# Writing the low half of each late weight slab over its raw weights, and splitting ten slabs ahead

## What was changed

Slabs from 64 (`S_HELD`, the thirteenth gate slab) on are handled in another way. The low part is written over the raw weights, in place. The two rings then both hold high parts, ten slabs in all, in turn. Splitting runs further ahead: `AHEAD` is s + 5 up to slab 59, grows by two a slab from there, and is s + 10 from slab 64 on. A raw place that holds such slabs is given back to the loads when TensorE has used the second of them, and no longer when it is split. The two latest raw places are used for other load numbers than before (`EXTRA_FROM`: loads 41 and 49, and no longer 46 and 51), each behind the same wait as before, `n_ready` and the last `yc_gated`.

```diff
@@ -145,8 +145,15 @@
 N_RAW = 3
 N_W = RING // 2
 
-EXTRA_FROM = ((S_V[0][3] + N_W) // 2 + N_RAW, (S_GATES + 6 + N_W) // 2 + N_RAW + 2, (S_CONV + N_W) // 2 + N_RAW + 5,
-              (S_WO + N_W) // 2 + N_RAW + 6)
+
+S_HELD = S_GATES + 12
+EXTRA_FROM = ((S_V[0][3] + N_W) // 2 + N_RAW, (S_GATES + 6 + N_W) // 2 + N_RAW + 2, S_ATTN // 2 + N_RAW + 4,
+              S_WO // 2 + N_RAW + 6)
+
+
+def AHEAD(s):
+    return min(s + RING, max(s + N_W, 2 * (s + N_W) - S_HELD)) if s + N_W >= S_HELD else s + N_W
+
 EXTRA_SLOTS = ((3, 4), (5, 6, 7), (8,), (9,))
 SLOT, LAST_IN_SLOT, LOAD_NUMBER = [], [], []
 _free = list(range(N_RAW))
...
@@ -207,7 +214,12 @@
         def sem(name):
             return ctx.enter_context(nc.semaphore(name))
 
-        raw = alloc("raw", [P, 2 * STAGE, GRANULE])
+        def alloc_both(name, shape, scope=ctx):
+            with ExitStack() as loading:
+                loaded = alloc(name, shape, F32, loading)
+            return loaded, alloc(name + "_lo", shape, F32R, scope)
+
+        raw, raw_lo = alloc_both("raw", [P, 2 * STAGE, GRANULE])
         w_hi = alloc("w_hi", [P, RING, GRANULE], F32R)
         w_lo = alloc("w_lo", [P, RING, GRANULE], F32R)
         vec = alloc("vec", [P, N_VEC])
...
@@ -406,22 +418,32 @@
         def flat(ap):
             return ap.rearrange("p a b -> p (a b)")
 
-        def raw_slot(d):
+        def raw_slot(d, lo=False):
             n = SLOT[d]
             if n < N_RAW:
-                return flat(raw[:, 4 * n:4 * n + 4, :])
+                return flat((raw, raw_lo)[lo][:, 4 * n:4 * n + 4, :])
             if n < N_RAW + 2:
-                return late_raw[:, n - N_RAW, :]
+                return (late_raw, late_lo)[lo][:, n - N_RAW, :]
             if n < N_RAW + 5:
-                return last_raw[:, n - N_RAW - 2, :]
-            return later_raw[:, :] if n == N_RAW + 5 else n_raw[:, :]
-
-        def raw_slab(s):
-            return raw_slot(s // 2)[:, s % 2 * SLAB:(s % 2 + 1) * SLAB]
+                return (last_raw, last_lo)[lo][:, n - N_RAW - 2, :]
+            return (later_raw, later_lo)[lo][:, :] if n == N_RAW + 5 else (n_raw, n_raw_lo)[lo][:, :]
+
+        def raw_slab(s, lo=False):
+            return raw_slot(s // 2, lo)[:, s % 2 * SLAB:(s % 2 + 1) * SLAB]
 
         def ring_slab(w, s):
             at = (G_END + 2 * s) % RING
             return flat(w[:, at:at + 2, :])
+
+        def hi_slab(s):
+            if s < S_HELD:
+                return ring_slab(w_hi, s)
+            n = (s - S_HELD) % RING
+            return ring_slab((w_hi, w_lo)[n % 2], S_HELD + n // 2)
+
+        def lo_slab(s):
+
+            return ring_slab(w_lo, s) if s < S_HELD else raw_slab(s, True)
 
         def staged(d, first, n, wide=GRANULE):
             at = STAGE * (d % 2) + first
@@ -510,7 +532,10 @@
 
                         sp.wait_ge(yc_gated, 4)
                     if LAST_IN_SLOT[d] is not None:
-                        sp.wait_ge(slab_split, 2 * LAST_IN_SLOT[d] + 2)
+                        if 2 * LAST_IN_SLOT[d] >= S_HELD:
+                            sp.wait_ge(slab_used, 2 * LAST_IN_SLOT[d] + 2)
+                        else:
+                            sp.wait_ge(slab_split, 2 * LAST_IN_SLOT[d] + 2)
                 sp.dma_start(raw_slot(d), w_slabs[N_LOADS + d]).then_inc(slab_loaded[SLOT[d]], 16)
                 if d == 2 * N_RAW:
@@ -576,7 +601,7 @@
                 return first, pe.matmul(dst, left[1], right[0], start=False, stop=stop)
 
             def weights(s, cols):
-                return ring_slab(w_hi, s)[:, cols], ring_slab(w_lo, s)[:, cols]
+                return hi_slab(s)[:, cols], lo_slab(s)[:, cols]
 
             def cols(k, width=P):
                 return slice(k * width, (k + 1) * width)
@@ -1111,15 +1136,16 @@
                     act.wait_ge(slab_loaded[SLOT[d]], 16 * LOAD_NUMBER[d])
                     if s >= N_W:
 
-                        act.wait_ge(slab_used, s - N_W + 1)
+                        n = s - S_HELD
+                        act.wait_ge(slab_used, s - N_W + 1 if n < 0 else S_HELD - N_W + n // 2 + 1 if n < RING else s - RING + 1)
                     else:
                         act.wait_ge(granule_used, G_END + 2 * s + 2 - RING)
-                    a.activation(ring_slab(w_hi, s), raw_slab(s), ACT.Copy).then_inc(slab_rounded, 1)
+                    a.activation(hi_slab(s), raw_slab(s), ACT.Copy).then_inc(slab_rounded, 1)
                     done[0] = s + 1
 
             def at_slab(s):
 
-                split_until(s + N_W)
+                split_until(AHEAD(s))
 
             def square(n, i):
                 if i >= 2:
@@ -1418,12 +1444,11 @@
                 split_to(G_END)
                 for s in range(done[0], min(n, N_SLABS)):
                     dve.wait_ge(slab_rounded, s + 1)
-                    v.tensor_tensor(ring_slab(w_lo, s), raw_slab(s), ring_slab(w_hi, s).bitcast(F32),
-                                    ALU.subtract).then_inc(slab_split, 1)
+                    v.tensor_tensor(lo_slab(s), raw_slab(s), hi_slab(s).bitcast(F32), ALU.subtract).then_inc(slab_split, 1)
                     done[0] = s + 1
 
             def at_slab(s):
-                split_until(s + N_W)
+                split_until(AHEAD(s))
 
             def prep(n, d, gain):
```

More of the change, by code:

```diff
@@ L241, in build_block @@
             n_lo = alloc("n_lo", [P, KT, P], F32R, attention)
-            late_raw = alloc("late_raw", [P, 2, 2 * SLAB], F32, attention)
+            late_raw, late_lo = alloc_both("late_raw", [P, 2, 2 * SLAB], attention)
             alloc("attention_rest", [P, 2 * KT * TOKENS - KEYS - 2 * D_MODEL - 2 * SLOTS * P - 2 * KT * P - 4 * SLAB], F32,
@@ L256, in build_block @@
             alloc("a_place", [P, KEYS + 2 * D_MODEL + 2 * SLOTS * P - 4 * KT * P], F32, second)
-            n_raw = alloc("n_raw", [P, 2 * SLAB], F32, second)
+            n_raw, n_raw_lo = alloc_both("n_raw", [P, 2 * SLAB], second)
             alloc("attention_place", [P, 2 * KT * TOKENS - KEYS - 2 * D_MODEL - 2 * SLOTS * P - 2 * SLAB], F32, second)
@@ L261, in build_block @@
             alloc("x_own_place", [P, sum(BLOCKS) * SLOTS * P + D_MODEL - 2 * FT * P], F32, second)
-            later_raw = alloc("later_raw", [P, 2 * SLAB], F32, second)
+            later_raw, later_lo = alloc_both("later_raw", [P, 2 * SLAB], second)
         alloc("h_place", [P, 2 * KT * TOKENS + 24 * PART])
@@ L302, in build_block @@
             alloc("scores_place", [P, 2 * KT * CONV_EACH + KEYS + P - 3 * D_MODEL - 512], F32, last)
-            last_raw = alloc("last_raw", [P, 3, 2 * SLAB], F32, last)
+            last_raw, last_lo = alloc_both("last_raw", [P, 3, 2 * SLAB], last)
             gain_row = alloc("gain_row", [P, D_MODEL], F32, last)
```

## The program it belongs to

```python
x = x + 0.5 * swiglu_ffn(rmsnorm(x, ffn1_norm), w_gate, w_up, w_down)        # D_FF = 2816
h = rmsnorm(x, mix_norm)
u_conv, q, k, v, g_conv, g_attn = split(h @ w_in)
y_conv = conformer_conv(u_conv, ...)   # GLU, causal depthwise conv of 31 taps, LayerNorm, silu, @ conv_w_out
y_attn = dilated_attention(q, k, v) @ attn_w_out   # 3 groups of 4 heads, merged by their softmax denominators
x = x + (sigmoid(g_conv) * y_conv + sigmoid(g_attn) * y_attn) @ w_o
x = x + 0.5 * swiglu_ffn(rmsnorm(x, ffn2_norm), ffn2_w_gate, ffn2_w_up, ffn2_w_down)
return rmsnorm(x, final_norm)
```

## The kernel as it stood

| | |
|---|---|
| time, median of 3 runs (lowest to highest) | 858.93 us (858.71 to 860.44) |
| the profiled execution's own time | 858.09 us |
| its span on the slowest core (all cores 852.8 to 856.2) | 856.2 us |
| PE, DVE, ACT, POOL busy | 832.0, 669.6, 397.5, 35.3 us |
| PE on the chain that ended last | 89% |
| DVE on that chain | 6% |
| HBM read | 120.74 MB |
| granted TensorE clock of that core | 0.998 |

### Its profile

The page is one execution under the profiler, slowest core; times in us unless marked ns, Lnnn a source line. Parts: engine busy times, 40 slices in busy tenths (PEclk is TensorE's granted clock), DMA queues, the critical chain, the costliest instruction groups (busy, mean ns, idle before and its releaser), DMA issues.

```text
span 856.2 us, 12382 instructions; the slowest of 8 cores (852.8 to 856.2 us)
## 1 busy us (share of the span) xinstructions
PE 832.0 (97%) x4924; PEld 786.5 (92%) x4924; DVE 669.6 (78%) x975; ACT 397.5 (46%) x491; POOL 35.3 (4%) x32
## 2 busy tenths in 40 slices
PE   3999999999999999999999999999999999899997
PEld 3999999999999999999999989988997787888886
DVE  3989977756677677774776966967989987989996
ACT  4634333413323324431443344364223678688885
POOL 0000000000000000000000531100000003000000
PEclk9999999999999999999999999999999999999999
DMA  8220322411322322141124125457233498999990
GB/s 249 96 99 1 99 66 83 147 51 50 99 58 91 99 74 75 56 143 50 50 75 172 58 91 184 185 201 249 99 108 130 131 310 280 317 342 343 344 324 25
DMA packets 21256, 122.06 MB, mean 143 GB/s; under 512 B 2496, under 2 KB 2768, under 8 KB 9424
## 3 DMA queue, kind: packets, MB, share of 16 engines
q1 hardware_dynamic: 20304, 119.02, 41.4%
q10 hardware_dynamic: 720, 1.70, 0.7%
q0 software_dynamic: 176, 0.55, 0.3%
HBM read 120.74 MB, written 0.52 MB: 142 GB/s over the span
## 4 chain that ended last, share of the span: by engine, by line
PE 89%; DVE 6%; ACT 1%; DMA 1%; POOL 1%; issue 1%; DVEq 0%; ACTq 0%; POOLq 0%
PE ps L574 11%; PE ps L576 11%; PE ps L575 11%; PE ps L663 9%; PE ps L662 9%; PE ps L659 9%; PE ps L606 8%; PE ps L608 8%; PE ps L604 8%; DVE w_lo L1421 3%; PE ps L628 1%; DMA vec<-vecs 1%; POOL y L559 1%; PE ps L852 1%; PE ps L633 1%
## 5 line engine op out<-in xcount | busy, mean ns | idle before, releaser
L1103 ACT ACTIVATE w_hi<-raw 128x1024 fp32r<-128x1024 f32 (+2 forms) x112 | 101.3, 911 | 159.6 <-PE ps L604 63.9
L1412 DVE TENSOR_TENSOR w_lo<-raw,w_hi 128x1024 fp32r<-128x1024 f32 (+2 forms) x112 | 115.6, 1040 | 48.4 <-ACT w_hi L1103 47.6
L1117 ACT ACTIVATE w_hi<-raw 128x1024 fp32r<-128x1024 f32 x92 | 96.5, 1058 | 85.3 <-PE ps L574 81.1
L1421 DVE TENSOR_TENSOR w_lo<-raw,w_hi 128x1024 fp32r<-128x1024 f32 x92 | 112.2, 1237 | 24.2 <-ACT w_hi L1117 23.2
L606 PE MATMUL ps<-f_lo,w_hi 128*128 128x352 f32 x352 | 112.4, 322 | 0.0
L604 PE MATMUL ps<-f_hi,w_hi 128*128 128x352 f32 x352 | 112.1, 320 | 0.0
L663 PE MATMUL ps<-h_hi,w_lo 128*128 128x352 f32 x288 | 92.8, 322 | 0.0
L662 PE MATMUL ps<-h_lo,w_hi 128*128 128x352 f32 x288 | 92.8, 322 | 0.0
L659 PE MATMUL ps<-h_hi,w_hi 128*128 128x352 f32 x288 | 92.7, 322 | 0.0
L608 PE MATMUL ps<-f_hi,w_lo 128*128 128x352 f32 x352 | 84.9, 322 | 0.0
L574 PE MATMUL ps<-h_hi,w_hi 128*128 128x288 f32 (+2 forms) x224 | 72.3, 323 | 0.0
(11 more groups left out here) (219 smaller groups left out, 1758.7 us busy)
## 6 DMA issues: line engine op xcount, KB each, us to landing
raw<-w_slabs SPq DMA_DIRECT2D x61, 1024.0 KB, 6.1
last_raw<-w_slabs SPq DMA_DIRECT2D x14, 1024.0 KB, 13.8
raw<-w_slabs SPq DMA_DIRECT2D x18, 768.0 KB, 6.6
late_raw<-w_slabs SPq DMA_DIRECT2D x10, 1024.0 KB, 12.5
raw<-w_slabs SPq DMA_DIRECT2D x22, 256.0 KB, 5.1
later_raw<-w_slabs SPq DMA_DIRECT2D x4, 1024.0 KB, 14.1
n_raw<-w_slabs SPq DMA_DIRECT2D x3, 1024.0 KB, 12.8
x_t<-x_in ACTq DMA_DIRECT2D x4, 352.0 KB, 11.6
```

The costliest lines, as they stand in the source:

```text
L1103: a.activation(ringed(w_hi, first, n, wide), staged(d, at, n, wide), ACT.Copy).then_inc(granule_rounded, n)
L1412: v.tensor_tensor(ringed(w_lo, first, n, wide), staged(d, at, n, wide), ringed(w_hi, first, n, wide).bitcast(F32), ALU.subtract).then_inc( ...
L1421: v.tensor_tensor(ring_slab(w_lo, s), raw_slab(s), ring_slab(w_hi, s).bitcast(F32), ALU.subtract).then_inc(slab_split, 1)
```

## Expected

TensorE was taken to bound the kernel; 858.9 us plus 2.2 us for the LayerNorm chain made 861.1 us, and 0.4 us for late loads was added: 861.5 us predicted, range 858.3 to 866.5.

## On the chip

Slower: a run takes 1.3% more time than it did.

The changed kernel took 870.65 us (median of 4 runs, 869.12 to 871.13), the kernel before 859.09 us beside it (858.71 to 860.44): a ratio of 1.0127, 95% interval 1.0114 to 1.0140, or 11.6 us more. The profiled execution took 869.12 us, its slowest core (core 1) 867.2 us.

A forecast was written before the change was run, and what follows sets the result against it.

The forecast's parts named there:

- the LayerNorm chain: Between gate slabs 60 and 64, ScalarE rounds two slabs more ahead of the root, so a_lo comes about 2.2 us later.
- the late loads: Load 41 waits for n, DMA idles around 720 us, ScalarE waits for slabs ten ahead before m_hi or h2; 0.4 us.
- What the change could win: From 680 us on, at most TensorE's 4.5 us of waits for VectorE work between splits; expected to win none.
- the case that I made for a gain: VectorE fills its idle time before 720 us, waits for mix and m_lo (2.5 us) go: 856.4 us; faster 0.12.
- The turned weights: Last head's, on ScalarE: five more roundings may make them late, but that wait hides in front of a_lo.

## Looking back

### Why the prediction was wrong

I forecast 861.5 us (858.3 to 866.5) and a loss by a longer LayerNorm chain; it is 870.65 us, against 859.09 us before. The direction was right, and the LayerNorm chain and the late loads do carry the loss; both were priced far too low, the chain at 2.2 us where it cost about 5, the loads at 0.4 us where they cost about 6.

The main cause of the measured outcome is the lead of ten slabs in streams that work in order. With the lead put back to five slabs, and all the rest of the change left in, the kernel took 859.27 us, a ratio of 1.0006 to the kernel before (0.9997 to 1.0016). With ten slabs only up to slab 87 it lost 5.5 us, and ten slabs from there on as well cost the other 6.1 us. Ten slabs only from slab 88 on cost 4.6 us, but in another place: the build-up then put eight subtractions ahead of the first hidden row instead of five, TensorE waited 2.9 us for it, and no wait near the end was left. It is the failing of the first stretch again, extra splits ahead of something that TensorE needs.

**What the change could win.** I said that TensorE waits for only 4.5 us in the stretch, all behind work that VectorE does between two splits, and that at a steady lead each point of the stream does as many splits as before, so that nothing is won. That held but for 1.2 us: the waits for mix fell from 1.4 to 0.2 us, and the wait for m_lo grew from 1.1 to 1.4 us. It was not tested apart, and it drowned in the rest.

**The LayerNorm chain.** This chain ends in a_lo, the low part of the last attention output, for which TensorE waits. I forecast that two more roundings of 1.08 us ahead of the LayerNorm's root make the chain 2.2 us later. They did move the product of y by 1.9 us. This is the first step that failed, as a whole: I took GpSimd's 7.45 us as fixed, and it took 10.50 us, because VectorE now had seven subtractions beside it instead of four. Five subtractions of 128 x 768 added there in the kernel before, without any change of lead, made the same eight operations take 11.02 us and the kernel 4 us slower (1.0048, 1.0033 to 1.0063). And where the two extra roundings were moved behind the root, GpSimd started earlier and took 12.71 us, and TensorE still waited 6.2 us for a_lo. So the term was not the roundings but the end of VectorE's queue of splits: 722.1 us on the profiled core, against 715.6 us on the same core before, 1.1 us of which it was late already; that is 5.4 us, and up to the first hidden chunk the core lost 5.0 us. Five more splits by then, at 1.13 us each, make 5.7 us and would have given the size in advance. In the case that I made for a gain I had even counted VectorE's idle time ahead of 720 us, 4.9 us long, as free. It was the time in which GpSimd did six of its eight operations.

In the changed kernel and in the one with the roundings moved, GpSimd's operations beside back-to-back subtractions mostly took 3.45 to 3.62 us each, about three subtractions (1.14 us apart), and those with VectorE idle 0.44 us. The Trainium skill, "SBUF — State Buffer", section "🔬 SBUF: two separate sides", says that a VectorE operation with two inputs in SBUF and a GpSimd operation that reads SBUF exclude each other for a whole instruction, by an exclusive lock. The trace agrees that they exclude each other, in that most of these operations took about eight times their own time; that one operation waited out about three subtractions is read from the trace.

**The turned weights.** I expected them late and hidden in front of a_lo. TensorE waited 0.8 us for them, and without that it would have waited as much longer for the same a_lo. Right.

**The loads.** I forecast that load 41, now behind n_lo, would leave the DMA engines idle near 720 us, and that ScalarE would then wait for slabs ten ahead with needed work behind. Both happened: the load queue waited 14.0 us for n_lo, and ScalarE 26.2 us for loads. The step that failed is its size, 0.4 us in the sum. I took it for most likely nothing; it was 5.1 us between the first and the last turned hidden chunk on the profiled core (76.3 us from the one to the other against 71.2; 1.0 us of it was there at a lead of five too), and 6.1 us in the time, by the kernel that kept ten slabs only up to slab 87. I looked for it at m_hi and h2 (the rounded rows of the mixing and of the second feed-forward's input), where the slack held; it came out 100 us later, at the hidden row f of the fifth chunk. Its gate on ScalarE, and f itself on VectorE, were done only after the rounding and the subtraction of a slab ten ahead, which had landed at 841.6 us. With the place behind n_lo first used by load 44, the kernel took 865.8 us, 4.9 us less. What made this loss is thus the pair: at a lead of five slabs load 41 still waited 9.1 us for n_lo and it cost nothing (859.27 us), and with the place given to load 44 the lead of ten cost 1.2 us in this stretch (865.8 against 864.6).

**The clock.** My sum had none of it. TensorE's wait of 5.9 us left it at a granted clock of 0.50, its lower level of 1.2 GHz, between 730 and 734 us, and the wait near the end left 0.66 over the 5 us that followed, which is 1.7 us lost there (5 x 0.34). It belongs to the price of both waits: TensorE waited 6.0 us longer than before from 600 us on (11.0 against 5.0) and was busy 4.1 us longer with the same work (836.1 against 832.0).

### What to carry to other kernels

In streams that work in order, a larger lead is a demand on every operation between: each point now waits for data that lands further in the future, so a lead has to be smaller than what is surely landed, and it should be built up where nothing critical stands behind; built up here ahead of the LayerNorm chain it cost 5.5 us, and ahead of the first hidden row 4.6 us. An idle VectorE isn't free while GpSimd works on something that is waited for; count GpSimd's end from the end of VectorE's queue and not from its own start (it came 2.3 us after it in the changed kernel, 2.8 us in the kernel before, 1.0 us with the five added subtractions). A transfer queue that works in order should not have a load behind a late event in front of loads whose places are free.

### What was unexpected of the hardware

Beside back-to-back float32 subtractions of 128 x 1024 on VectorE, GpSimd made almost no headway: one operation of 128 x 128 in 3.5 us instead of 0.44 us. In the changed kernel and in the one with two roundings moved behind the root its last operation ended 2.3 us after VectorE fell idle, though it had started 1.9 us apart, counted from the square of y. Beside the five added subtractions of 128 x 768 it fared better: the median of its eight operations was 1.14 us, the longest 3.25 us.
